# Two loops instead of three around an expert's blocks, and the order of two groups of transposes, in a mixture-of-experts stage

### What does this kernel compute?

```python
def moe(h, w_router, b_router, w1, b1, w2, b2):
    logits = jnp.dot(h, w_router) + b_router
    top_v, top_i = lax.top_k(logits, TOP_K)
    gates = jax.nn.softmax(top_v, axis=-1)
    ...
    def expert_block(args):
        xb, e = args
        a = jnp.dot(xb, w1[e]) + b1[e]
        x_glu = jnp.minimum(a[:, :D_FF], SWIGLU_LIMIT)
        x_lin = jnp.clip(a[:, D_FF:], -SWIGLU_LIMIT, SWIGLU_LIMIT)
        mid = x_glu * jax.nn.sigmoid(SWIGLU_ALPHA * x_glu) * (x_lin + 1.0)
        return jnp.dot(mid, w2[e]) + b2[e]
    ...
    out = jnp.zeros((N + 1, D)).at[row_tok].add(ys * row_gate[:, None])
```

### What does the change do?

The three nested loops around an expert's block (starts 0; 32, 64; 96 to 256, with a test at each level) become two loops of three, which step by 96 and by 32 tokens, with a test at each level. In TensorE's part of a block the three transposes of `selg` are placed ahead of the two transposes of `mid`; their waits and counts go with them.

```diff
@@ run_experts (run by TensorE, VectorE, ScalarE) @@
-                with eng.Fori(0, 2 * CAP, CAP) as p:
-                    with eng.If(count > p):
-                        with eng.Fori(p, 2 * p + CAP, CAP) as o:
-                            with eng.If(count > 2 * o - p):
-                                with eng.Fori(2 * o - p, 6 * o - 4 * p + CAP, CAP) as c:
-                                    with eng.If(count > c):
-                                        n = eng.snap(done, min_val=0, max_val=NEXP * CHUNKS)
-                                        first = nc.s_assert_within(c, 0, CHUNKS * CAP - CAP, ...)
-                                        block_of(n, turn, name, before, first)
-                                        eng.reg_add(done, done, 1)
+                with eng.Fori(0, 3) as o:
+                    with eng.If(count > o * (3 * CAP)):
+                        with eng.Fori(0, 3) as c:
+                            with eng.If(count > o * (3 * CAP) + c * CAP):
+                                n = eng.snap(done, min_val=0, max_val=NEXP * CHUNKS)
+                                block_of(n, turn, name, before, o * (3 * CAP) + c * CAP)
+                                eng.reg_add(done, done, 1)
@@ pe_pass @@
                 sum_back(1)
                 sum_back(2)
-                pe.wait_ge(S["midr"], n + 1)
-                for m in range(2):
-                    ins = tp(ps[:, 3, P * m:P * m + P], mid[:, m::2], ident)
-                ins.then_inc(S["mt_ps"], 1)
                 pe.wait_ge(S["selg"], n + 1)
                 for t in range(3):
                     ins = tp(ps[:, 5, P * t:P * t + P], selg[:, t, :, :].rearrange("p q s -> p (q s)"), ident)
                     if t == 0:
                         ins.then_inc(S["w_used"], 1)
                 ins.then_inc(S["selT_ps"], 1)
+                pe.wait_ge(S["midr"], n + 1)
+                for m in range(2):
+                    ins = tp(ps[:, 3, P * m:P * m + P], mid[:, m::2], ident)
+                ins.then_inc(S["mt_ps"], 1)
                 pe.wait_ge(S["mt"], n + 1)
```

More of the change, by code:

```diff
@@ L324, in expert @@
                 name = expert_at(eng, e) if named else None
-                with eng.Fori(0, 2 * CAP, CAP) as p:
-                    with eng.If(count > p):
-                        with eng.Fori(p, 2 * p + CAP, CAP) as o:
-                            with eng.If(count > 2 * o - p):
-                                with eng.Fori(2 * o - p, 6 * o - 4 * p + CAP, CAP) as c:
-                                    with eng.If(count > c):
-                                        n = eng.snap(done, min_val=0, max_val=NEXP * CHUNKS)
-                                        first = nc.s_assert_within(c, 0, CHUNKS * CAP - CAP, skip_runtime_bounds_check_because="p, o, c of the three loops give 0; 1, 2; 3 to 8 times CAP")
-                                        block_of(n, turn, name, before, first)
-                                        eng.reg_add(done, done, 1)
+                with eng.Fori(0, 3) as o:
[5 more added lines that the diff above has]
+                                eng.reg_add(done, done, 1)
             with nc.Fori(0, NEXP // TURNS, engines=[eng.engine], hint_back_edge=eng is nc.tensor) as g:
```

### What did one profiled run look like?

The page is one execution under the profiler, slowest core; times in us unless marked ns, Lnnn a source line. Parts: engine busy times, 40 slices in busy tenths (PEclk is TensorE's granted clock), DMA queues, the critical chain, the costliest instruction groups (busy, mean ns, idle before and its releaser), DMA issues.

```text
span 1304.4 us, 25968 instructions
## 1 busy us (share of the span) xinstructions
PE 1157.2 (89%) x8837; PEld 441.6 (34%) x8838; DVE 576.3 (44%) x1306; ACT 223.3 (17%) x428; POOL 80.4 (6%) x188
## 2 busy tenths in 40 slices
PE   5999788979998899999999987899999978999994
PEld 4765445433332233323332322233333322332321
DVE  4999844444342433434333432333344332443433
ACT  3102433131110111111111111011111110111112
POOL 2268300000000000000000000000000000000000
PEclk9999998959998999999999997899999988999997
DMA  9425592870799998998999999989997999799994
GB/s 248 148 79 173 196 359 76 347 281 1 291 419 421 421 381 362 421 422 339 411 422 421 421 422 420 421 331 421 422 422 322 422 421 421 306 420 422 420 419 163
DMA packets 80707, 445.31 MB, mean 341 GB/s; under 512 B 16640, under 2 KB 17728, under 8 KB 31904
## 3 DMA queue, kind: packets, MB, share of 16 engines
q1 hardware_dynamic: 80672, 444.87, 84.5%
HBM read 442.33 MB, written 2.51 MB: 341 GB/s over the span
## 4 chain that ended last, share of the span: by engine, by line
PE 55%; DMA 12%; DVE 11%; SPq 8%; issue 6%; DVEq 4%; ACT 1%; POOL 0%; ACTq 0%
PE ps L1540 21%; PE ps L1529 10%; SPq L464 7%; DMA w_glu<-in_w_moe_dram 6%; DMA ring<-in_w_moe_dram 6%; PE ps L1548 6%; PE ps L1555 5%; PE ps L1567 3%; PE ps L1445 2%; PE ps L1564 1%; PE ps L1580 1%; DVEq L323 1%; DVE ring L882 1%; DVE ring L887 1%; DVEq L315 1%
## 5 line engine op out<-in xcount | busy, mean ns | idle before, releaser
L1540 PE MATMUL ps<-ring,uni 128*32 128x512 f32 x2032 | 231.0, 594 | 7.5 <-DMA ring<-in_w_moe_dram 7.5
L1114 DVE TENSOR_TENSOR x<-x,ps 128x1024 f32<-128x1024 f32 x158 | 186.8, 1209 | 9.3 <-PE ps L1529 8.3
L1135 DVE TENSOR_SCALAR uni<-ps 128x256 f32<-128x256 f32 x51 | 21.7, 425 | 351.4 <-PE ps L1540 351.4
L1529 PE MATMUL ps<-uni 64*128 64x512 f32 x624 | 170.1, 651 | 2.2 <-DVE x L1114 1.3
L1555 PE MATMUL ps<-uni 128*32 128x256 f32 x1224 | 84.0, 411 | 46.3 <-issue 31.2
L1540 PEld LDWEIGHTS ps<-ring,uni 128*32 128x32 f32 x2032 | 62.1, 110 | 169.2 <-issue 153.9
L1548 PE MATMUL ps<-ring,uni 128*32 128x512 f32 x896 | 106.4, 600 | 13.4 <-DMA ring<-in_w_moe_dram 7.5
L744 ACT ACTIVATE uni<-uni 128x256 f32<-128x256 f32 x51 | 21.3, 417 | 499.6 <-DVE uni L1135 499.6
L1529 PEld LDWEIGHTS ps<-uni 64*128 64x128 f32 x624 | 53.8, 194 | 97.8 <-issue 88.7
L744 ACT ACT_TABLE_LOAD x51 | 65.4, 1283 | 73.3 <-issue 73.2
L1555 PEld LDWEIGHTS ps<-uni 128*32 128x32 f32 x1224 | 38.8, 116 | 110.8 <-issue 65.0
(11 more groups left out here) (363 smaller groups left out, 1225.8 us busy)
## 6 DMA issues: line engine op xcount, KB each, us to landing
ring<-in_w_moe_dram SPq DMA_DIRECT2D x232, 1024.0 KB, 23.6
tmp<-in_w_moe_dram SPq DMA_DIRECT2D x38, 1024.0 KB, 24.9
kv_rows<-in_w_moe_dram SPq DMA_DIRECT2D x19, 1024.0 KB, 22.8
w_glu<-in_w_moe_dram SPq DMA_DIRECT2D x19, 1024.0 KB, 25.3
mixer<-in_w_moe_dram SPq DMA_DIRECT2D x19, 1024.0 KB, 20.3
uni<-in_w_moe_dram SPq DMA_DIRECT2D x19, 1024.0 KB, 22.7
accT<-in_w_moe_dram SPq DMA_DIRECT2D x19, 1024.0 KB, 24.3
low<-in_w_moe_dram SPq DMA_DIRECT2D x19, 1024.0 KB, 25.3
```

Of the source, the lines that this page charges most:

```text
L1114: tt(rows(t), rows(t), ps[0:TILES[t][1], b0:b0 + 2, :], ALU.add).then_inc(S["acc"], 1)
L1529: ins = mm(ps[:, b0 + c, :], selT[rows, P * t:P * t + P], y[rows, :], start=True, stop=True)
L1540: ins = mm(hidden(q), xe[:, k % 2, quarter(k // 2)], slot(turn, k)[:, :, NQ * q:NQ * q + NQ], start=False, stop=(k == 7), skip_group_check ...
```

### How long did it take before?

| what | value |
|---|---|
| time, median of 3 runs | 1306.21 us (1303.54 to 1306.63) |
| time of the profiled execution | 1306.21 us |
| its span | 1304.4 us |
| TensorE matmul (PE) busy | 1157.2 us, 89% |
| VectorE (DVE) busy | 576.3 us, 44% |
| ScalarE (ACT) busy | 223.3 us, 17% |
| HBM read | 442.33 MB, 341 GB/s over the span, up to 422 GB/s in a fortieth of it |
| blocks of 32 tokens run | 51 |

### What was predicted before the run?

The prediction took weight transfers and TensorE as nearly in balance (chain 20% DMA and its queue, 55% PE). Loops 77 us plus transposes 20 us made 97 us; less 43 us absorbed, 54 us remained: 1360 us, range 1328 to 1390.

### Did it help?

The kernel now needs 1.1% more time.

| | before | after |
|---|---|---|
| median time | 1305.10 us (1303.54 to 1306.63, 4 runs) | 1318.68 us (1317.38 to 1320.57, 4 runs) |
| span of the profiled execution | 1304.4 us | 1318.7 us |
| PE busy | 1157.2 us | 1142.0 us |
| idle in front of the gather's matmuls | 46.3 us | 74.5 us |

The ratio is 1.0106, with a 95% interval of 1.0089 to 1.0122: the changed kernel is about 14 us slower.

What follows compares the result with a forecast made beforehand.

Steps and rivals of the forecast that it cites:

- 43 us absorbed: Expert stage: some 43 of 97 us added would vanish where PE waits for weights, one-block experts being consumed faster than loaded.
- That added PE time shows except where weights are waited for: Expert stage: work added to PE lengthens the time except where PE waits for weights; 54 of 97 us remain.
- The price of a failing test, 1.45 us: Before an expert's first block: each failing test with its loop step costs PE about 1.45 us.
- One level of loops less saves 0.5 us: Loops around an expert's blocks: one nesting level less saves an estimated 0.5 us per expert.
- The mix of experts, 16 of one block, 12 of two, 4 of three: Expert stage: the 46.3 us of gather idle fit 12 experts of two blocks, about 16 of one, 4 of three.
- The loops' term: Before experts' first blocks: 3.85 us for 16 experts of one block and 0.95 us for 16 others, 77 us.
- The transposes, 0.4 us a block: Before the second product: selg transposes moved ahead delay mid's by about 0.4 us, baring the mt wait; 51 blocks, 20 us.
- The rival, that failing tests cost a few tenths each and hide altogether: Between experts: failing tests run over fetched instructions, the rest hides behind weight transfers; about 1306 us, chance of same 0.06.

### Why was the prediction wrong: the direction held, the size of a failing test did not?

The change replaced three nested loops around an expert's blocks by two loops of three, and put the `selg` transposes ahead of the `mid` ones. The prediction was 1360 us from 1306, as 97 us of added PE time less 43 us absorbed. Measured were 1318.7 us from 1305.1. The kernel did become slower, but by 1.1%, which a limit of 2% counts as the same; the prediction had given that 0.06.

The main cause of the loss is the tests that fail after an expert of one block. The old loops fail one test there and the new ones four; PE's idle ahead of the next expert grows from 0.9 to 2.65 us, at 18 of the 31 steps between experts, 32 us in all. The new loops with the old order of transposes took 1314.4 us (1307 to 1319) against 1303.9; the new order with the old loops took 1309.1. So the loops are about two thirds of the loss, though the spread leaves their share open by some 5 us. With the refills of weights halved in both kernels, so that PE never waits for expert weights, the change costs 48.1 us (1243.3 to 1291.4). In the profiles of these two runs the expert stage grows by 50.3 us, and 32.7 of them are idle ahead of the gather, the first matmuls of a block (38.6 to 71.3).

- **That added PE time shows except where weights are waited for: right in mechanism, the share too small.** The change costs 48 us without weight waits and 14 us with them, so 34 of 48 us were absorbed, seven tenths. The prediction had 43 of 97, less than half, and gave no working for the 43. In the traces PE's waits for expert weights fall from 31.4 to 14.8 us, and the same matmuls take 9.3 us less: fewer stretches at half the clock follow waits for weights, though the longer idle ahead of the gather adds some of its own, about 8 us.
- **The price of a failing test, 1.45 us: wrong, and the main mistake.** It was the difference of two rows of PE's idle, 2.38 us after an expert of two blocks (two failing tests) and 0.93 us after one of one block (one failing test). The first of them stood at the start of a round of five experts, where the loop over rounds adds 0.5 to 0.6 us. The usual row after two blocks has 1.81 us, and the difference is then 0.9. One more failing test put into the new loops for every expert raised the idle from 2.65, 1.86 and 1.03 us to 3.46, 2.65 and 1.85: 0.8 us each. VectorE's rows, which gave 1.07 us, had been set beside PE's as the same step, though they said something smaller; and the larger of them, 4.44 us, stood at the start of the same round, where about 4.1 us is usual after two blocks and 3.5 after three.
- **One level of loops less saves 0.5 us: too low.** Three more failing tests at 0.8 us would add 2.4 us after an expert of one block, and the idle grew by 1.75, so the shorter nest gives back about 0.65; this is an estimate, which takes the tests of the outer loop to cost what the inner one's do, and no run tried that. After two or three blocks one more failing test comes out at 0.05 to 0.1 us net, where 0.95 had been forecast. Of the 1.75 us, 0.2 are the multiplications in the new tests: with loops that step in tokens the idle is 2.44.
- **The mix of experts, 16 of one block, 12 of two, 4 of three: wrong.** There are 19, 7 and 6. The sum of the idle was split by the same 2.38 us row. This miss made the term smaller, not larger: with the right mix, 18 x 3.85 + 13 x 0.95 would have been 82 us. The loops' term was 77 us and is about 33 (18 x 1.75 + 1).
- **The transposes, 0.4 us a block: right in mechanism, too large.** The order was to delay the `mid` transposes and lay bare the wait for `mt`. `mid` is ready when PE arrives, its transposes start 0.38 us later, and the wait for `mt` lies bare: 0.52 us in place of 0.19. But 0.28 us is what a block grows by, 14 us in place of 20. From the start of the `mid` transposes to the second product it is now 0.92 us in place of 1.02, probably because their weight load now starts 0.11 us ahead of their first matmul, where the two formerly started together; no run tried that by itself.
- **The rival, that failing tests cost a few tenths each and hide altogether: not what happened.** They cost 0.8 us each, and hide for the most part but not altogether.

With the measured sizes the prediction's own sum is 32 + 1 + 14 = 47 us, close to the 48.1 us measured where PE never waits for weights. How the absorption divides between the two parts is not settled: alone, they cost about 10 and 5 us, and the runs of the loops alone lie 12 us apart.

### What carries over to other kernels?

Before two rows are subtracted, make sure that only the disputed thing differs between them: take several rows of each kind, and look at which outer loop each stands in. In a kernel with tests at run time count the tests that fail in the commonest case, here one block, since that is where they stand bare between two matmuls. Where two limits are nearly in balance, a cost in front of one engine is repaid in part by the waits for the other; halving the other's traffic shows how large the cost is without that. Longer idle can cost clock on top: with one more failing test for each expert the stage's matmuls took 912.1 us in place of 896.5.

### What did the runs show of the hardware?

On VectorE more than half of a failing test is time behind its taken branches. The view of the inner loop's line in the changed kernel, by engine queue (duration in ns, least, median and most):

```profile
L327 DVEq COMPARE_BRANCH  x96: 43/66/72, 303.4 to 1297.5; - x96
L327 PEldq COMPARE_BRANCH  x96: 70/222/257, 304.8 to 1299.0; - x96
L327 ACTq COMPARE_BRANCH  x96: 42/53/60, 307.5 to 1301.1; - x96
```

The chain of waits on VectorE's queue, through one failing test of the inner loop (start, length, what):

```profile
954.16 0.06 DVEq L328
954.22 0.21 issue
954.43 0.04 DVEq L327
...
954.50 0.07 DVEq L327
954.56 0.21 issue
954.77 0.11 DVEq L327
...
954.92 0.06 DVEq L328
```

From one test (L328) to the next VectorE needs 0.76 us, and 0.42 us of that are two pieces of 0.21 us of "issue", one behind the branch over the block and one behind the branch back. On TensorE the whole step costs 0.8 us, and there the branch instruction itself is recorded longer where it is taken. The branch back, which is taken in two of three steps, has 222 ns by the median. The branch of the test by the view of its line:

```profile
L328 PEldq COMPARE_BRANCH  x96: 65/79/233, 281.2 to 1298.5; - x96
```

Of these 96 records, the 51 of tests that let a block run have less than 90 ns, and the 45 of failing tests, which branch over the block, have 200 ns or more.

The Trainium skill, page "Advanced Engine Details and Errata", section Control Flow Timing, gives a compare-and-branch as about 108 ns. For the branch back it is here 53 ns by the median on ScalarE and 66 on VectorE, without the issue time behind it, and 222 ns on TensorE, and these measurements decide.

An idle of 2.4 to 3.5 us in front of the gather is sometimes followed by half the clock: behind 2.62 us in the changed kernel the gather took 2.79 us rather than 1.50, and with one more failing test the granted clock was 0.50 (1.2 GHz) over 4 us behind 3.45 us of idle. Other idles of 2.66 and 3.48 us were followed by 1.50 us. Why some and not others, these runs don't settle.
